# A triangular inverse inside a gated DeltaNet phase: the 16x16 diagonal blocks move from doubling on TensorE to a solve on VectorE by way of DRAM

## The chip, the cores and the metric

One NeuronCore of one Trainium2 chip runs the whole program. The metric is the device time of one execution in microseconds (us). The median of three runs of the kernel before is 3360.06 us.

## The reference, cut to what matters

The model is a backbone of four layers over 256 context and 512 latent tokens (T = 768) of width 1024. Layers 0 and 3 are bidirectional gated DeltaNet, layer 1 is a gated linear recurrence, layer 2 is windowed attention. In a DeltaNet layer each of 16 value heads, in each of two directions, solves a unit lower triangular system per chunk:

```python
kb = k * beta[..., None]
a_mat = jnp.where(strict, jnp.einsum("bhncd,bhnmd->bhncm", kb, k) * decay, 0.0)
t_mat = a_mat + jnp.eye(cs, dtype=f32)
sol = lax.linalg.triangular_solve(t_mat, rhs, left_side=True, lower=True, unit_diagonal=True)
...
v_new = u_i - w_i @ s
o_i = q_i @ s + qk_i @ v_new
s = s * d_i + k_i.T @ v_new
```

The kernel uses chunks of 128 tokens instead of 64, so one head has 6 chunks and needs the inverse of 6 matrices of 128x128 per direction.

## The kernel before, in words

**Phases.** The program runs a start phase, an adaLN phase and then, for each of the four layers, a mixer phase and an output phase, with a barrier between phases. The change lies in `gdn_phase` (line 625), which runs twice: for layer 0 and for layer 3 (the last, in which context outputs are skipped). VectorE is called DVE in the profile, TensorE is PE, ScalarE is ACT, GpSimd is POOL and the DMA-issuing SyncE is SP.

**Slots and positions.** A unit is one value head (16 per layer, `GU`), both directions together (`d` = 0 forward, 1 backward). The phase is a software pipeline over slots n = -2 to 16. In slot n the scan over chunks of unit n runs (`scan`), the inverse of unit m = n+1 is made (`levels`), and the projections and small products that later units need are filled in (`fill`, by the plan of `fill_plan`, line 546). A slot has 19 positions p = 0 to 18 (`POS`). Each engine is one program written by hand in order of p: on PE at every p first `levels`, then `scan`, then the fills that the plan puts there. An engine works strictly in its order, and every wait is a semaphore wait in front of an instruction.

**The inverse.** At p = 1 DVE makes `NAT[d]`, the negated strictly triangular part N for the 6 chunks, in f32 (line 1334: 128x768). ACT makes a bf16 copy `NATb` (line 1163). The inverse M and its transpose M^T are kept in bf16 in `Mb` and `MTb`, which POOL sets to the identity (lines 1447 and 1448). Then blocks are doubled in size, 1, 2, 4, ..., 64 (levels lv = 0 to 6, `LEVELS`):

- Level 0 is at p = 2: twelve 128x64 and two 128x384 matmuls (lines 961, 963), and four predicated copies on DVE (lines 1349, 1351) under the masks `env.m4`.
- Level lv from 1 on has two positions. At p = 2 lv + 1 PE multiplies NATb by half the columns of Mb (line 973, twelve matmuls 128x64) and ACT copies the product to `Xb` (line 1168). At p = 2 lv + 2 PE multiplies that by MTb, in both orientations (lines 984 and 986, 24 matmuls), and DVE writes it into Mb and MTb under the mask of the level, four copies of 128x384.
- So p = 3 to 8 hold levels 1 to 3, and p = 9 to 14 levels 4 to 6. At p = 15 to 18 one Newton step in split bf16 refines the inverse to `MT` (f32), which the next slot's scan uses.

POOL makes the low parts of N (lines 1451 to 1455) that the Newton step wants at p = 15. DVE and PE carry on the scan of unit n beside this: at p % 3 = 0 PE does line 1031 (k against the state) and DVE line 1380; at p % 3 = 1 PE does line 1039 and ACT copies; at p % 3 = 2 PE does lines 1046 to 1054 and DVE lines 1385 to 1397.

**SP's order in a slot** (line 836 on): the two `QD` loads of unit m (line 842, 384 KB each), the six small `load_el` DMAs (wait: fill E3 done), `load_x` (line 798; wait: fill X1 done), the store of `OT` to `scratch` (line 853), `load_v` (801) and `load_z` (804).

**Start of layer 0.** SP loads two pairs of tiny columns (lines 823 and 825) as soon as DVE has cleared `stat`; ACT waits for them before anything else.

## Time and profile before

| what | value |
|---|---|
| runs | 3359.83, 3360.06 and 3364.39 us, median 3360.06 |
| span of the profiled execution, first to last instruction | 3362.7 us |
| its own device time | not listed apart from the three above; all three lie within 2.9 us of its span |
| busy: PE / PEld / DVE / ACT / POOL | 3184.5 / 2066.8 / 1745.8 / 1475.9 / 637.6 us |
| PE busy, share of the span | 95% |
| mean granted TensorE clock | 0.978 of full speed |
| DMA, share of 16 engines | 21.7%, 216420 packets |
| the two DeltaNet phases | about 154 to 1290 us and 2246 to 3290 us |

Busy time is the time in which an engine has at least one instruction in flight. PE's matmuls overlap, so the mean of one (190 ns for a 128x64 matmul) is its latency and not its cost; the cost is read from how far the next one starts behind it. PEld is the load of weights, which overlaps with PE.

### The profile page before, as it was taken

To read this page: it belongs to the slowest core of one execution; us is meant where nothing else is said; L and a number is where in the kernel's file an instruction comes from. 1 tells how busy PE (TensorE), PEld (TensorE's weight loads), DVE (VectorE), ACT (ScalarE), POOL (GpSimd) and SP (SyncE) were. 2 spreads that over 40 slices of the span, in tenths; PEclk is the share of its full clock that TensorE was granted. 3 is DMA by queue.
4 is the path that set the end of the run, shared out by engine and by line. 5 is a ranking of instruction groups with operands and counts; after the bars stand their busy time and mean duration, and the time that the engine had idled before them with its cause. 6 is when DMAs were issued, how large, how long until landed. Compare 5 with 4: busy or idle time off the path is not lost. (4 is left out here: it accounts for less than half of the span.)

```text
span 3362.7 us, 57300 instructions
## 1 busy us (share of the span) xinstructions
PE 3184.5 (95%) x22569; PEld 2066.8 (61%) x22569; DVE 1745.8 (52%) x3567; ACT 1475.9 (44%) x3027; POOL 637.6 (19%) x524
## 2 busy tenths in 40 slices
PE   5779999999999999999999999897999999999998
PEld 2347777777777764455445555444676767767663
DVE  1146666666666652244433334244666766666642
ACT  3135545545545531156423445234455555555521
POOL 0013322322232220011001010002323232232300
PEclk9789999999999999999999999897999999999999
DMA  9811111111111127022311012001112111111135
GB/s 376 305 40 39 41 45 34 50 41 45 50 41 45 31 65 261 0 61 67 123 32 38 25 39 88 32 16 50 36 43 55 42 54 38 54 40 42 42 109 193
DMA packets 216679, 238.16 MB, mean 71 GB/s; under 512 B 19290, under 2 KB 159780, under 8 KB 216292
## 3 DMA queue, kind: packets, MB, share of 16 engines
q1 hardware_dynamic: 216420, 234.57, 21.7%
q8 instruction: 179, 2.93, 0.4%
q14 instruction: 80, 0.66, 0.1%
HBM read 214.87 MB, written 19.66 MB: 70 GB/s over the span
## 5 line engine op out<-in xcount | busy, mean ns | idle before, releaser
L917 PE MATMUL ps<-hT,W 128*128 128x512 f32 (+1 forms) x2656 | 1007.9, 507 | 2.9 <-DVEq L192 2.0
L917 PEld LDWEIGHTS ps<-hT,W 128*128 128x128 f32 x2656 | 467.6, 192 | 206.0 <-issue 164.9
L1349 DVE CAST_PREDICATED arena<-mask,ps 128x384 bf16<-128x384 uint32 x448 | 252.5, 564 | 242.1 <-PE ps L986 180.0
L1168 ACT CAST arena<-ps 128x384 bf16<-128x384 f32 x384 | 166.5, 479 | 339.4 <-PE ps L973 339.0
L2352 PE MATMUL ps<-arena 128*128 128x512 f32 x712 | 311.1, 595 | 2.7 <-SPq L192 2.5
L1351 DVE CAST_PREDICATED arena<-mask,ps 128x384 bf16<-128x384 uint32 x448 | 249.9, 558 | 0.0
L2352 PEld LDWEIGHTS ps<-arena 128*128 128x128 f32 x712 | 134.6, 191 | 167.4 <-issue 162.6
L1987 PE MATMUL ps<-hT,W 128*128 128x512 f32 (+1 forms) x608 | 218.2, 493 | 0.9 <-DMA W<-in_att_w_in 0.7
L1461 POOL TENSOR_TENSOR arena<-arena 128x768 f32<-128x768 f32 (+1 forms) x32 | 43.5, 1360 | 921.2 <-ACT arena L1204 921.2
L1324 DVE SCALAR_TENSOR_TENSOR arena<-arena,vec 128x770 f32<-128x770 f32 (+1 forms) x192 | 189.6, 988 | 6.8
L986 PEld LDWEIGHTS ps<-arena 128*128 128x128 bf16 x2304 | 147.1, 99 | 50.8 <-issue 45.7
L984 PEld LDWEIGHTS ps<-arena 128*128 128x128 bf16 x2304 | 153.8, 99 | 38.5 <-issue 27.5
L1186 ACT ACTIVATE arena<-ps,arena 128x128 f32<-128x128 f32 x320 | 117.9, 379 | 123.1 <-PE ps L1039 123.1
L984 PE MATMUL ps<-arena 128*128 128x64 bf16 x2304 | 166.2, 194 | 3.3 <-ACT arena L1168 3.3
L986 PE MATMUL ps<-arena 128*128 128x64 bf16 x2304 | 166.2, 194 | 0.0
L973 PEld LDWEIGHTS ps<-arena 128*128 128x128 bf16 x2304 | 97.0, 99 | 111.6 <-issue 64.9
L1477 POOL TENSOR_TENSOR arena<-arena 128x768 f32<-128x768 f32 (+1 forms) x32 | 49.2, 1537 | 586.6 <-DVE arena L1397 586.6
L1380 DVE SCALAR_TENSOR_TENSOR arena<-ps,arena 128x128 f32<-128x128 f32 x320 | 98.8, 344 | 112.8 <-PE ps L1031 110.4
L1387 DVE SCALAR_TENSOR_TENSOR arena<-arena,ps 128x128 f32<-128x128 f32 x256 | 86.4, 343 | 129.0 <-PE ps L1054 104.7
L2166 DVE TENSOR_REDUCE arena<-ps 128x1 f32<-128x256 f32 (+2 forms) x96 | 61.5, 641 | 164.0 <-PE ps L2026 102.8
L1987 PEld LDWEIGHTS ps<-hT,W 128*128 128x128 f32 x608 | 107.3, 190 | 63.7 <-issue 52.5
L1467 POOL TENSOR_TENSOR W<-W,arena 128x768 f32<-128x768 f32 (+1 forms) x64 | 97.3, 1541 | 227.2 <-DVE arena L1436 227.2
(290 smaller groups left out, 6105.9 us busy)
## 6 DMA issues: line engine op xcount, KB each, us to landing
arena<-in_ada_w SPq DMA_DIRECT2D x24, 2048.0 KB, 19.7
W<-in_gdn_w_in SPq DMA_DIRECT2D x95, 512.0 KB, 4.0
W<-decay_rows SPq DMA_DIRECT2D x64, 384.0 KB, 4.9
arena<-in_gdn_w_out SPq DMA_DIRECT2D x32, 512.0 KB, 10.3
W<-in_gdn_w_out SPq DMA_DIRECT2D x30, 512.0 KB, 3.4
arena<-gated SPq DMA_DIRECT2D x32, 384.0 KB, 8.2
gated<-arena SPq DMA_DIRECT2D x24, 384.0 KB, 2.4
W<-in_att_w_in SPq DMA_DIRECT2D x16, 512.0 KB, 4.0
```

Source lines behind the costliest of these rows:

```text
L917: mm = pe.matmul(ps[:, b, 0:t1 - t0], w[:, i, :], env.hT[:, i, t0:t1], start=(i == 0), stop=(i == KD - 1))
L984: pe.matmul(ps[:, 2 * d + 1, c * 64:(c + 1) * 64].rearrange("p (b s) -> p b s", s=s), MTb[d][:, c], xcol[:, c], start=True, stop=True)
L986: mm = pe.matmul(ps[:, 2 * d, c * 64:(c + 1) * 64].rearrange("p (b s) -> p b s", s=s), Xb[d][:, c], tcol[:, c], start=True, stop=True)
L1168: act.copy(half_cols(Xb[d], s, d), ps[:, 2 * d, 0:384].rearrange("p (c b s) -> p c b s", c=NT, s=s)).then_inc(*inxe.up(m, lv, d))
L1186: act.activation(v.VK[:, d], ps[:, 4 + d, P:2 * P], ACT.Copy, scale=sc_col(KDEC, c, m, d)).then_inc(*rve.up(m, s, d, "k"))
L1324: dve.scalar_tensor_tensor(acc[:, lo:CONVW], pad[:, lo + w:w + CONVW], col(w), acc[:, lo:CONVW], ALU.mult, ALU.add).then_inc(*sig.up(key, w))
L1349: dve.copy_predicated(half_cols(Mb[d], s, d), wide(env.m4[:, d, lv]), src_m).then_inc(*inm.up(m, lv, d, "m"))
L1351: dve.copy_predicated(half_cols(MTb[d], s, 1 - d), wide(env.m4[:, 1 - d, lv]), src_t).then_inc(*inm.up(m, lv, d, "t"))
L1380: dve.scalar_tensor_tensor(v.R[:, d], ps[:, 4 + d, 0:P], sc_col(NEG, c, m, d), v.vtok[:, c], ALU.mult, ALU.add).then_inc(*rr.up(m, s, d))
L1467: pool.tensor_tensor(qd, qd, v.q[:, LO:T], ALU.mult).then_inc(*qdd.up(m, d))
L1987: mm = pe.matmul(ps[:, b, 0:t1 - t0], w[:, i, :], env.hT[:, i, t0:t1], start=(i == 0), stop=(i == KD - 1))
L2352: return pe.matmul(ps[:, bank(n) + i, :], g_at(k)[:, t * P:(t + 1) * P], w_at(k)[:, i * 512:(i + 1) * 512], start=(k == first), stop=(k == ...
```

## The change

**Constants.** `FIRST_LEVEL` = 4, `BLK` = 16, `NBLK` = 48 (6 chunks x 8 blocks), `PITCH` = 129 and `SOLVE_AT` are new. The masks of levels 0 to 3 are gone. New DRAM tensors are `nat` (f32) and `inv` (bf16), with 129 rows per chunk, so that the 48 diagonal blocks of a direction lie at one stride. New tiles in SBUF are `turned`, `blk`, `prod` and `diagb`.

**What it does.** At p = 1 DVE also transposes `NAT[1]` in 32x32 blocks to `turned`. SP writes NAT[0] and `turned` to DRAM (`blocks_out`) and reads the diagonal blocks back as one 16x16 block per partition, 96 partitions. DVE inverts them at p = 4, 5 and 6, after its scan work of these positions, with 14 steps of one multiplication and one addition, each behind a wait on the one before, and then copies rows and columns to bf16. SP writes these into the blocks of `inv` in DRAM (four DMAs), waits, and reads whole matrices back into Mb and MTb (four DMAs), whose other elements were zeroed once in DRAM at the start of layer 0. Levels 0 to 3 on PE, ACT and DVE are gone. PE's level 4 at p = 9 waits for the last of these DMAs.

```diff
+FIRST_LEVEL = 4
+SOLVE_AT = {4: (1, 6), 5: (6, 11), 6: (11, BLK - 1)}
...
+        def blocks(dram):
+            return dram.rearrange("c p n -> (c p n)").rearrange("(k x) -> k x", k=NBLK)[:, 0:BLK * P].rearrange("k (r n) -> k r n", n=P)[:, :, 0:BLK]
+        def rows(dram):
+            return dram[:, 0:P, :].rearrange("c p n -> p c n")
+        def blocks_out(m):
+            sp.wait_ge(natd.sem, natd.at(m, 0))
+            sp.dma_start(rows(a["nat"][0]), NAT[0]).then_inc(*nat_out.up(m, 0))
+            sp.wait_ge(turned.sem, turned.at(m))
+            sp.dma_start(rows(a["nat"][1]), v.turned).then_inc(*nat_out.up(m, 1))
+            sp.wait_ge(nat_out.sem, nat_out.at(m, 1))
+            for d in BOTH:
+                sp.dma_start(v.blk[NBLK * d:NBLK * (d + 1)], blocks(a["nat"][d])).then_inc(*blk_in.up(m, d))
+        def blocks_in(m):
+            sp.wait_ge(diag_in.sem, diag_in.at(m - 1, 1, 1))
+            sp.wait_ge(solved.sem, solved.at(m, "cols"))
+            for k in range(2):
+                for d in BOTH:
+                    sp.dma_start(blocks(a["inv"][k, d]), v.diagb[NBLK * d:NBLK * (d + 1), k ^ 1 ^ d]).then_inc(*diag_out.up(m, k, d))
+            sp.wait_ge(diag_out.sem, diag_out.at(m, 1, 1))
+            sp.wait_ge(rf.sem, rf.at(m - 1, "t3", 1))
+            for k, t in enumerate((Mb, MTb)):
+                for d in BOTH:
+                    sp.dma_start(t[d], rows(a["inv"][k, d])).then_inc(*diag_in.up(m, k, d))
...
         if l:
             ahead(sp)
+        else:
+            sp.wait_ge(t_set.sem, t_set.at("xb0"))
+            for k in range(2):
+                for d in BOTH:
+                    sp.dma_start(rows(a["inv"][k, d]), Xb[0]).then_inc(*cleared.up(k, d))
+            sp.wait_ge(cleared.sem, cleared.at(1, 1))
...
+            if m in U:
+                blocks_out(m)
             if 0 <= m and m + 1 < GU:
                 sp.wait_ge(ad.sem, ad.at(n, "E3"))
                 load_el(m + 1)
             if n + 1 in TILES:
                 sp.wait_ge(ad.sem, ad.at(n, "X1"))
                 load_x(n + 1)
+            if m in U:
+                blocks_in(m)
...
         def levels(m, p, sides=BOTH):
+            if p < 2 * FIRST_LEVEL + 1:
+                return
+            if p < 15 and p % 2:
                 lv = (p - 1) // 2
                 for d in BOTH:
-                    pe.wait_ge(inm.sem, inm.at(m, lv - 1, d, "t"))
+                    if lv == FIRST_LEVEL:
+                        pe.wait_ge(natb.sem, natb.at(m, d))
+                        pe.wait_ge(mtf.sem, mtf.at(m - 1, d))
+                        pe.wait_ge(diag_in.sem, diag_in.at(m, 1, 1))
+                    else:
+                        pe.wait_ge(inm.sem, inm.at(m, lv - 1, d, "t"))
...
+                dve.transpose(flat(v.turned), flat(NAT[1])).then_inc(*turned.up(m))
+            elif p < 2 * FIRST_LEVEL + 2:
+                return
...
+        blk, prod = v.blk[0:2 * NBLK], v.prod[0:2 * NBLK]
+        def solve(m, lo, hi):
+            if lo == 1:
+                dve.wait_ge(blk_in.sem, blk_in.at(m, 1))
+                dve.memset(flat(blk)[:, ::BLK + 1], 1.0).then_inc(*solved.up(m, "one"))
+            for t in range(lo, hi):
+                left = blk[:, 0:t, t:t + 1].broadcast_to([2 * NBLK, t, BLK - 1 - t])
+                row = blk[:, t:t + 1, t + 1:BLK].broadcast_to([2 * NBLK, t, BLK - 1 - t])
+                out, part = blk[:, 0:t, t + 1:BLK], prod[:, 0:t, t + 1:BLK]
+                if t > 1:
+                    dve.wait_ge(solved.sem, solved.at(m, (t - 1, "add")))
+                dve.tensor_tensor(part, left, row, ALU.mult).then_inc(*solved.up(m, (t, "mul")))
+                dve.wait_ge(solved.sem, solved.at(m, (t, "mul")))
+                dve.tensor_tensor(out, out, part, ALU.add).then_inc(*solved.up(m, (t, "add")))
+            if hi == BLK - 1:
+                dve.tensor_copy(v.diagb[0:2 * NBLK, 0], blk).then_inc(*solved.up(m, "rows"))
+                dve.tensor_copy(v.diagb[0:2 * NBLK, 1], blk.rearrange("p a b -> p b a")).then_inc(*solved.up(m, "cols"))
...
                 if n in U and 2 <= p <= 17 and p % 3 != 1:
                     scan(n, p)
+                if p in SOLVE_AT and m in U:
+                    solve(m, *SOLVE_AT[p])
...
                 for d in BOTH:
-                    pool.wait_ge(rf.sem, rf.at(m - 1, "t3", d))
-                    pool.tensor_copy(Mb[d], idb).then_inc(*minit.up(m, d, "m"))
-                    pool.tensor_copy(MTb[d], idb).then_inc(*minit.up(m, d, "t"))
-                for d in BOTH:
                     pool.wait_ge(natb.sem, natb.at(m, d))
+                    pool.wait_ge(rf.sem, rf.at(m - 1, "r0", d))
+                    if d == 0:
+                        pool.wait_ge(nat_out.sem, nat_out.at(m, 1))
+                    else:
+                        pool.wait_ge(turned.sem, turned.at(m))
                     pool.tensor_tensor(NAT[d], NAT[d], NATb[d], ALU.subtract).then_inc(*nlo.up(m, d, "rest"))
```

Some semaphores of the other two mixer phases are now shared with those of this one; their waits are the same.

## Rows read from the trace of the kernel before

**Rows 1.** The page: busy time of each engine over the span.
```profile
PE 3184.5 (95%) x22569; PEld 2066.8 (61%) x22569; DVE 1745.8 (52%) x3567; ACT 1475.9 (44%) x3027; POOL 637.6 (19%) x524
```

**Rows 2.** Stretches of layer 0: window, length, busy (count) PE, PEld, DVE, ACT, POOL, clock, DMA, GB/s.
```profile
596.13:661.30 65.17, 65.17 (x591) 47.94 (x590) 40.80 (x82) 34.09 (x73) 18.84 (x16) 1.00 0.16 44
601.37:602.07 0.70, 0.70 (x16) 0.62 (x14) 0.05 (x1) 0.00 (x0) 0.64 (x2) 1.00 0.00 0
604.68:605.03 0.35, 0.35 (x13) 0.35 (x12) 0.09 (x1) 0.00 (x0) 0.35 (x1) 1.00 0.00 0
607.28:608.00 0.72, 0.72 (x26) 0.72 (x24) 0.05 (x1) 0.52 (x1) 0.72 (x1) 1.00 0.00 0
```

**Rows 3.** Timeline, layer 0, one slot: start, length, engine, line.
```profile
596.13 0.96 DVE L1334 TENSOR_TENSOR arena<-arena 128x768 f32<-128x768 f32 x1 [2.63 <-issue]
614.64 0.57 PE L1031 MATMUL ps<-arena 128*128 128x128 f32 x3
623.75 0.51 PE L973 MATMUL ps<-arena 128*128 128x64 bf16 x12
```

**Rows 4.** The same, layer 0, the next slot, then the first unit and the last.
```profile
661.30 0.96 DVE L1334 TENSOR_TENSOR arena<-arena 128x768 f32<-128x768 f32 x1 [2.71 <-issue]
689.37 0.51 PE L973 MATMUL ps<-arena 128*128 128x64 bf16 x12
...
224.69 0.96 DVE L1334 TENSOR_TENSOR arena<-arena 128x768 f32<-128x768 f32 x1 [4.33 <-ACT arena L1125]
244.46 0.50 PE L973 MATMUL ps<-arena 128*128 128x64 bf16 x6 [3.16 <-DVE arena L1351]
...
1181.65 0.96 DVE L1334 TENSOR_TENSOR arena<-arena 128x768 f32<-128x768 f32 x1 [2.71 <-issue]
1206.02 0.46 PE L973 MATMUL ps<-arena 128*128 128x64 bf16 x10
```

**Rows 5.** The same in layer 3, two slots that repeat.
```profile
2530.82 0.96 DVE L1334 TENSOR_TENSOR arena<-arena 128x768 f32<-128x768 f32 x1 [2.62 <-issue]
2553.60 0.51 PE L973 MATMUL ps<-arena 128*128 128x64 bf16 x12
2588.59 0.96 DVE L1334 TENSOR_TENSOR arena<-arena 128x768 f32<-128x768 f32 x1 [2.71 <-issue]
2613.08 0.51 PE L973 MATMUL ps<-arena 128*128 128x64 bf16 x12
```

**Rows 6.** DMA issues of the whole span: tiles, count, KB each, median us to landing.
```profile
arena<-in_lru_w_ri SPq DMA_DIRECT2D x16, 64.0 KB, 2.0
decay_split<-arena SPq DMA_DIRECT2D x24, 24.0 KB, 1.6
```

**Rows 7.** The DMA view of 607 to 612 us, in which one load (line 798) runs.
```profile
q1 hardware_dynamic: 1040, 0.52, 37.2%
W<-in_gdn_w_in SPq DMA_DIRECT2D x1, 512.0 KB, 3.9
```

**Rows 8.** The DMA view of 194 to 200 us, stores of rows of 1536 bytes.
```profile
q1 hardware_dynamic: 369, 0.33, 22.3%
```

**Rows 9.** DVE groups of the whole span: line, shapes, count, busy us, mean ns, idle before.
```profile
L2172 DVE TENSOR_TENSOR arena<-arena 128x4 f32<-128x4 f32 x24 | 3.9, 163 | 0.8
L2137 DVE CAST arena<-cst 128x256 bf16<-128x256 f32 x1 | 0.3, 295 | 0.2 <-ACTq L192 0.2
```

**Rows 10.** Stretches around the start of layer 3, columns as in rows 2.
```profile
2266.00:2272.00 6.00, 0.00 (x0) 0.00 (x0) 5.29 (x5) 0.69 (x2) 0.00 (x0) 0.82 0.01 1
2272.00:2276.00 4.00, 3.61 (x9) 2.35 (x10) 3.83 (x6) 0.88 (x2) 0.00 (x0) 0.50 0.00 0
```

**Rows 11.** Timeline of the start of layer 0: column loads, memsets, first waiting reader.
```profile
160.15 0.70 DVE L1259 MEMSET arena<- 128x768 bf16 x1
178.35 1.26 DVE L1273 TENSOR_SCALAR arena<-ps,stat 128x256 f32<-128x256 f32 x2 [13.94 <-PE ps L476]
```

More of the change, by code:

```diff
@@ L74, in shape_constants @@
     cst = np.concatenate([ident, ones, upper, lower, cap_f, cap_b, perm, cos, sin, band], axis=1)
-    mask = np.zeros((P, 2, LEVELS, P // 2), np.uint32)
-    for lv in range(LEVELS):
+    mask = np.zeros((P, 2, LEVELS - FIRST_LEVEL, P // 2), np.uint32)
+    for lv in range(FIRST_LEVEL, LEVELS):
         blk = r >> lv
@@ L164, in build @@
         env.band = env.cst[:, 7 * P + 2 * SEQ:]
-        env.m4 = env.mask[:].rearrange("p (two l c) -> p two l c", two=2, l=LEVELS)
+        env.m4 = env.mask[:].rearrange("p (two l c) -> p two l c", two=2, l=LEVELS - FIRST_LEVEL)
         env.held = ctx.enter_context(nc.semaphore("held"))
@@ L953, in levels @@
         def levels(m, p, sides=BOTH):
-            if p == 2:
-                for d in BOTH:
-                    pe.wait_ge(natb.sem, natb.at(m, d))
-                    pe.wait_ge(mtf.sem, mtf.at(m - 1, d))
-                    icol = env.identb[:].rearrange("p (b two s) -> p b two s", two=2, s=1)[:, :, d, :]
-                    for c in range(NT):
-                        pe.matmul(ps[:, 2 * d, c * 64:(c + 1) * 64].rearrange("p (b s) -> p b s", s=1),
-                                  NATb[d][:, c], icol, start=True, stop=True)
-                    mm = pe.matmul(ps[:, 2 * d + 1, 0:384], env.identb[:],
-                                   NATb[d].rearrange("p c (b two) -> p (c b) two", two=2)[:, :, 1 - d], start=True, stop=True)
-                    mm.then_inc(*inx.up(m, 0, d))
-            elif p < 15 and p % 2:
+            if p < 2 * FIRST_LEVEL + 1:
+                return
+            if p < 15 and p % 2:
                 lv = (p - 1) // 2
@@ L1506, in lru_phase @@
     lama = Sig(env, "lru_lam_act", 1)
-    wu = seq("w_u", per(*one), 16)
-    wz = seq("w_z", per(*one), 16)
+    wu = Seq(env, "gdn_w_x", per(*one), 16)
+    wz = Seq(env, "gdn_w_z", per(*one), 16)
     wg = seq("w_g", per(*four), 16)
-    st = seq("st", per(*one), 16)
+    st = Seq(env, "gdn_st", per(*one), 16)
     ud = seq("u_done", per(*one))
@@ L1519, in lru_phase @@
     sq = seq("root", per(*two))
-    cv = seq("conv", per(*four))
+    cv = Seq(env, "gdn_convv", per(*four))
     iu = seq("iu", per(*[(d, i) for d in range(2) for i in range(2)]))
@@ L1523, in lru_phase @@
     scn = seq("scan", per((0,), (1,), (2,)))
-    og = seq("og", per(*two))
+    og = Seq(env, "gdn_og", per(*two))
     U0 = D
@@ L1846, in att_phase @@
     cst = seq("cst", [(k,) for k in ("band", "dup0", "dup1", "pdup0", "pdup1")])
-    wkv = seq("w_kv", [(g, i) for g in G for i in range(2)], 16)
-    wq = seq("w_q", [(g, u) for g in G for u in range(2)], 16)
+    wkv = Seq(env, "gdn_w_v", [(g, i) for g in G for i in range(2)], 16)
+    wq = Seq(env, "gdn_w_x", [(g, u) for g in G for u in range(2)], 16)
     wz = [seq("w_z", [(g,) for g in G], 16), Seq(env, "gdn_w_z", [(g,) for g in G], 16)]
-    st = seq("st", [(g,) for g in G], 16)
-    ad = seq("fill_done", order)
-    aev = seq("fill_act", [key for key in order if key[1] not in on_dve])
+    st = Seq(env, "gdn_st", [(g,) for g in G], 16)
+    ad = Seq(env, "gdn_fill_done", order)
+    aev = Seq(env, "gdn_fill_kept", [key for key in order if key[1] not in on_dve])
     dev = seq("fill_dve", [key for key in order if key[1] in on_dve])
```

52 lines of the change are left out of this document (31 added, 21 removed).

## The prediction, made before the changed kernel was run

> **What bounds the kernel now.** I read first the page's busy times: PE is busy for 3184.5 of 3362.7 us [rows 1], so the end is set by how much PE has to do and by what it waits for. Then a stretch of one slot: between two makings of N, 65.17 us, PE is busy for 65.17 us [rows 2]. DVE has 24 us of idle time in the same slot, ACT 31, POOL 46, and the DMA engines are used to 0.16. A DeltaNet slot is therefore a closed train of PE work: what leaves PE shortens it one to one, and any wait in front of a PE instruction lengthens it one to one, since PE has no hole into which the wait could fall. That makes two questions: how much leaves PE, and when what PE now waits for at position 9 is there.
>
> **What leaves PE.** Level 0 is one stretch of 0.70 us, line 973 of a level 0.35 us, lines 984 and 986 of a level 0.72 us [rows 2]. Levels 0 to 3 are 0.70 + 3 x (0.35 + 0.72) = 3.91 us a unit, and 125 us in 32 units. If PE never waited, the time would be 3235 us. The six ACT copies and sixteen DVE copies (about 0.56 us each) of a unit, and four POOL copies, leave engines that have idle time; they are worth nothing by themselves.
>
> **What PE waits for instead.** I put T = 0 where DVE starts to make N (line 1334), and follow the new chain to the last load of MTb.
>
> - N of both directions: 0.96 us apart, so ready at 1.92 [rows 3]. The transpose of NAT[1] is not in the trace. It lies between the 0.3 us of a 256-wide copy [rows 9] and twice the 0.96 us of a 768-wide f32 operation; I take 0.96, the row of the same size. Ready at 3.0.
> - DMAs. The loads of 64 KB land after 2.0 us, the stores of 24 KB after 1.6 us [rows 6]. These are mostly latency. A load of 512 KB lands after 3.9 us, and while it runs 1040 packets keep 16 engines busy for 37.2% of 5 us: 28.6 ns a packet and engine [rows 7]. With 64 packets per engine that is 1.8 us on top of 2.1 us of latency. So a group of transfers costs 1.6 us (store) or 2.1 us (load) plus 28.6 ns per packet of each engine, plus 0.1 us for SP to wake. No row shows packets of 64 or 32 bytes. I take the same 28.6 ns, from the 512-byte packets, the nearest in size. Bounds: nothing at all for the packet, and 58 ns (369 packets at 22.3% of 6 us [rows 8]).
> - NAT out: rows of 512 bytes, 768 packets, 48 per engine: 1.6 + 1.4 = 3.0. The first of the two is under way beforehand. Landed at 6.1.
> - Blocks in: 2 DMAs x 48 blocks x 16 rows of 64 bytes = 1536 packets, 96 per engine: 2.1 + 2.75. Landed at 11.05. The six `load_el` DMAs are queued behind these on SP, as are `load_x` and, behind the second half, the store of OT and the loads of V and Z: all are wanted in the next slot or later and cost nothing, unless the chain takes most of a slot.
> - The solve: 28 operations. A 128x4 one takes 163 ns with 33 ns of idle time at the wait (0.8 us in 24) [rows 9], a 768-wide one 960, so about 191 ns plus 1.04 ns per element beyond a few. The elements are the sum of t(15 - t) = 560, twice: 28 x 0.191 + 1.2 = 6.5 us, in parts of 2.3 (p = 4), 2.5 (p = 5) and 1.8 (p = 6), and 0.7 for the two copies, of which the plain one is 0.3 [rows 9]. DVE is held at p = 4 until the blocks are in, and its scan work of p = 5 (1.2 us) and p = 6 (0.6 us) is queued behind; PE waits for that, but only before the same wait at p = 9, so it isn't counted twice. 11.1 + 2.3 + 1.2 + 2.5 + 0.6 + 1.8 + 0.7 = 20.2.
> - A second gate on this: the last part comes after the scan work of p = 6, which wants PE's line 1031. That is at T = 18.5 [rows 3], less the 2.84 us of PE work gone before it, 15.7; 0.5 for the matmuls, 0.6, 1.8 and 0.7 make 19.3. So even with free transfers in front the solve isn't done before 19.3 in layer 0.
> - Rows and columns out: 4 DMAs x 768 rows of 32 bytes = 3072 packets, 192 per engine: 0.1 + 1.6 + 5.5. Landed at 27.4.
> - Mb and MTb in: 4 x 768 rows of 256 bytes, again 192 per engine: 0.1 + 2.1 + 5.5. Landed at **35.1**.
>
> The Trainium skill, "DMA: Bandwidth & Descriptors", Specifications, wants at least 512 bytes in a transfer for line rate and says that below it the engine does a read-modify-write. No run here shows that; it speaks against this change, and what it would do is a rival below.
>
> **Against when PE wanted it.** Before, line 973 of level 4 started at T = 27.62 and 28.07 in the two slots that alternate in layer 0 [rows 3, 4], on average 27.85, and at 22.78 and 24.49 in layer 3, 23.64 [rows 5]. That work now starts at 35.1: 7.25 us later in layer 0 and 11.46 in layer 3 (this is net of the 3.91 us that left). 14 units of each: 101.5 + 160.4 us. The first unit has no scan beside it, so its chain ends at 33.3, against 19.8 before: 13.5. The last has 24.4 before: 10.7 [rows 4]. For the first and last unit of layer 3, 2 us more each, an estimate. Together 52.4 us. Sum: **+314 us**.
>
> **The clock.** PE would now stand idle for 11 us a slot in layer 0 and 15 in layer 3. At the start of layer 3 PE is idle for 6 us and the granted clock falls to half; it is still 0.50 for the next 4 us, of which PE is busy for 3.6 [rows 10], and after that it is full again. Those 4 us at 1.2 GHz do the work of 2 us at 2.4. I add 2 us for each of 32 units, 64 us. Bounds: nothing, and twice that.
>
> **Small edits.** The mask shrinks by 256 KB in the start phase: under 1 us. At the start of layer 0 SP first writes zeros, from the memset at 160.15 on: 1.6 + 5.5 us and then the two column pairs, so the columns land near 175; their readers wait for PE until 178.35 [rows 11]. That costs nothing; the cover is some 3 us, and each us beyond it would cost one, once. POOL loses four copies and starts the low parts earlier; they are wanted at p = 15, so nothing.
>
> Total: +314 + 64 = +378 us. The sum is made against the profiled execution, whose span is 3362.7 us; the median 3360.06 is 0.1% from it. Prediction 3360 + 378 = **3738 us**.
>
> **Rivals.**
>
> - *The clock stays up.* The same chain, but PE finds 2.4 GHz after each wait. For it: after idle gaps of 2 to 3 us the clock held in most places. Against: 6 us were enough to lose it [rows 10]. Time 3674. Chance 0.13.
> - *Small packets cost more than large ones*, up to the 58 ns of rows 8. The 528 packets per engine in the chain then add 15.5 us a unit, 497 us: about 4235. For it: no row has stores of 32 bytes, and rows 8 are the only stores to DRAM of this kind. Against: rows 8 also holds idle latency of short queues. The read-modify-write rule of the Trainium skill ("DMA: Bandwidth & Descriptors", Specifications) would be a reason for such a price. Chance 0.2.
> - *Small packets cost half*, 14.3 ns: the chain is 7.5 us shorter (6.4 in layer 0, because of the gate at p = 6), 225 us less: 3513. Chance 0.1.
> - *Faster: the chain fits.* Place: the eight DMAs between solve and level 4. If packets cost nothing, four stores take 1.6 us and three issues of 0.3, four loads 2.0 and the same: 5.3 us with SP's waking. Level 4 would start at 24.6 in layer 0 and about 21.9 in layer 3: 3.25 and 1.7 us earlier than before, some -68 us in all, 3292. It decides from below about 10 ns a packet, a third of what rows 7 show. For it: nothing but that no row has small packets. It can't give the full 125 us, as the gate at p = 6 stays. Chance 0.07.
> - *It doesn't do what it says:* the wait at p = 9 would be no wait, if level 4 could run ahead. It can't; the wait is in PE's own order. No chance of its own.
>
> **Numbers.** The forecast (28.6 ns, clock lost) has 0.5, and 3738 is its time; its own range, with packets from 22 to 36 ns, is 3630 to 3870. All slower cases together have 0.93. The range that leaves out no more than 2 in 10 goes from 3480, just below the case of half the price, to 4050, about 47 ns a packet. A measurement can tell 0.2% (7 us) from no change. Faster by more: 0.06. Within: 0.02. Slower: 0.92.
>
> **What would show it.** In the changed kernel's profile: (1) lines 961 and 963 gone and half of 973, 984, 986 left; (2) PE idle in front of level 4's line 973, ended by a DMA on `diag_blocks`, some 11 us in layer 0 and 15 in layer 3; (3) the slot length 72 to 75 us in layer 0 against 65.17; (4) the DVE solve about 6.5 us a unit, with blocks landing near T = 11; (5) small packets of about 28.6 ns, four stores in 7 us, four loads in 8 us; (6) clock 0.5 for some 4 us after each wait. The prediction is wrong if the last load lands before T = 24 (layer 0) or 20 (layer 3), or if PE shows busy all through p = 9; it is right by the wrong step if the wait is ended at the blocks' way in or the solve and not at the DMAs behind it.

## The result and the profile after

The changed kernel takes 3582.24 us (median of four runs, 3574.42 to 3583.65) against 3359.94 for the kernel before on the same chip: ratio 1.0649 [1.0632, 1.0665], so 222 us slower. The prediction was 3738, range 3480 to 4050. The sign, the mechanism and the range held, and the size of the loss was forecast 1.7 times too large: 378 us against 222. The profiled execution has a span of 3572.6 us, 209.9 more than the one before, and all sums below are against that.

The page of the changed kernel: busy line and packets, then four groups (line, engine, operation, tiles, count | busy us, mean ns | idle before, and what ended it) and one kind of DMA (count, KB each, median us to landing).

```profile
PE 3140.4 (88%) x18665; PEld 1991.6 (56%) x18665; DVE 1844.5 (52%) x4079; ACT 1396.4 (39%) x2835; POOL 534.9 (15%) x396
DMA packets 520844, 294.85 MB, mean 83 GB/s; under 512 B 274330, under 2 KB 464100, under 8 KB 520484
L1022 PE MATMUL ps<-arena 128*128 128x64 bf16 x1152 | 60.0, 209 | 221.8 <-DMA arena<-diag_blocks 219.0
L1430 DVE TENSOR_TENSOR arena<-arena 96x14 f32<-96x14 f32 (+6 forms) x448 | 189.3, 423 | 15.4
L1428 DVE TENSOR_TENSOR arena<-arena 96x14 f32<-96x14 f32 (+6 forms) x448 | 131.0, 292 | 45.1 <-issue 32.8
L1524 POOL TENSOR_TENSOR arena<-arena 128x768 f32<-128x768 f32 x64 | 105.1, 1642 | 333.1 <-DMA nat_rows<-arena 333.1
arena<-diag_blocks SPq DMA_DIRECT2D x128, 192.0 KB, 3.1
```

PE has 3904 matmuls fewer than in [rows 1], and is busy for 44 us less, not for 125. Part of the rest came back as matmuls at a lower clock (below); how all of it divides was not worked out. Its idle time grew from 178 to 432 us. 219 us of that stand in front of line 1022, the first matmul of level 4 (973 in the kernel before), and a DMA on `diag_blocks` ends every one of the 32 waits; the waits of the first unit of each layer are 20.9 and 24.3 us long. The second new wait is at p = 6, where the scan's k times state waits for VectorE: 48.6 us in 15 places, all in layer 3. It stands in front of the wait at level 4 in the same slot.

One slot of layer 0, to be held against [rows 3]. T = 0 is 836.67. Timeline of the changed kernel by engine: start, length, engine, line.

```profile
836.67 2.04 DVE L1383 TENSOR_TENSOR arena<-arena 128x768 f32<-128x768 f32 x2 [2.71 <-issue]
838.74 0.98 DVE L1386 STREAM_TRANSPOSE arena<-arena 128x768 f32<-128x768 f32 x1
...
845.21 1.53 DVE L1428 TENSOR_TENSOR arena<-arena 96x14 f32<-96x14 f32 x1 [0.51 <-issue]
...
846.77 1.56 DVE L1430 TENSOR_TENSOR arena<-arena 96x14 f32<-96x14 f32 x1
...
849.54 1.53 DVE L1430 TENSOR_TENSOR arena<-arena 96x36 f32<-96x36 f32 x1
...
857.27 0.18 DVE L1430 TENSOR_TENSOR arena<-arena 96x14 f32<-96x14 f32 x1
...
857.69 0.37 DVE L1435 CAST arena<-arena 96x256 bf16<-96x256 f32 x1
...
845.07 1.64 POOL L1528 TENSOR_TENSOR arena<-arena 128x768 bf16<-128x768 f32 x1
846.67 1.64 POOL L1524 TENSOR_TENSOR arena<-arena 128x768 f32<-128x768 f32 x1
...
849.32 1.70 POOL L1528 TENSOR_TENSOR arena<-arena 128x768 bf16<-128x768 f32 x1
...
842.32 0.90 SPq L846 DMA_DIRECT2D arena<-nat_rows  x2
...
858.13 2.03 SPq L854 DMA_DIRECT2D diag_blocks<-arena  x4
861.81 2.14 SPq L859 DMA_DIRECT2D arena<-diag_blocks  x4
...
866.97 0.80 PE L1022 MATMUL ps<-arena 128*128 128x64 bf16 x12 [5.86 <-DMA arena<-diag_blocks]
```

The chain in T: N 0 to 2.0, transpose to 3.05, blocks asked for at 5.65, in by 8.5, solved at 21.4, four stores issued from 21.46, four loads from 25.14, level 4 at 30.30. Before, level 4 started at 27.85. The slot is 69.8 us long. In layer 3 the solve ends at 20.95, level 4 starts at about 29.8 (before 23.64) and a slot takes 66.6 us (before 58.7).

The same slot in stretches: window, length, busy (count) of PE, PEld, DVE, ACT and POOL, granted clock, DMA share, GB/s.

```profile
863.00:866.00 3.00, 0.00 (x0) 0.00 (x0) 0.00 (x0) 0.00 (x0) 0.00 (x0) 0.94 1.08 243
866.00:868.00 2.00, 1.03 (x14) 1.06 (x15) 0.00 (x0) 0.52 (x2) 0.00 (x0) 0.50 0.09 19
868.00:870.00 2.00, 2.00 (x6) 1.24 (x6) 1.54 (x3) 1.97 (x4) 0.00 (x0) 0.50 0.03 8
870.00:872.00 2.00, 2.00 (x4) 0.51 (x3) 1.05 (x2) 0.59 (x2) 1.33 (x1) 0.50 0.03 11
872.00:874.00 2.00, 2.00 (x31) 1.76 (x30) 1.12 (x3) 0.58 (x3) 2.00 (x2) 0.88 0.46 186
874.00:876.00 2.00, 2.00 (x22) 1.57 (x21) 0.83 (x2) 1.41 (x5) 1.96 (x2) 1.00 0.10 18
```

For 3 us no compute engine does anything while the DMA engines are full. Then PE runs at 0.50, that is 1.2 GHz, from 867 to 872, and it is back at 2.4 GHz after 874. From level 4 to the end of the slot PE now needs 69.8 - 30.3 = 39.5 us; before it was 65.17 - 27.62 = 37.55. On average over the slots of layer 0 it is 39.3 against 37.1, 2.1 us more, and in layer 3 36.8 against 35.1.

The DMA view of the same transfers, first the stores (858 to 861.8), then the loads (861.8 to 867).

```profile
q1 hardware_dynamic: 3136, 0.10, 40.5%
...
q1 hardware_dynamic: 3136, 0.79, 66.9%
```

3136 packets are 196 per engine. The stores of 32 bytes take 0.405 x 3.8 / 196 = 7.9 ns each, the loads of 256 bytes 0.669 x 5.2 / 196 = 17.8 ns. The four stores are paced by their issue (2.03 us) and the 2.2 us to landing of the last. While the loads run, the DMA engines are full.

### The profile page after: what moved, and what is told of

The parts are those of the page before. It is cut to its first block and busy times, and to the rows that moved or that the text cites. A ratio compares the mean times of both kernels' runs of the same rounds, so it can differ in the third digit from the quotient of the medians.

```text
span 3572.6 us, 49748 instructions
## 1 busy us (share of the span) xinstructions
PE 3140.4 (88%) x18665; PEld 1991.6 (56%) x18665; DVE 1844.5 (52%) x4079; ACT 1396.4 (39%) x2835; POOL 534.9 (15%) x396
## 5 line engine op out<-in xcount | busy, mean ns | idle before, releaser
L970 PE MATMUL ps<-hT,W 128*128 128x512 f32 (+1 forms) x2656 | 1069.5, 533 | 4.2 <-DVEq L196 2.0
L970 PEld LDWEIGHTS ps<-hT,W 128*128 128x128 f32 x2656 | 495.4, 204 | 232.4 <-issue 186.1
L1022 PE MATMUL ps<-arena 128*128 128x64 bf16 x1152 | 60.0, 209 | 221.8 <-DMA arena<-diag_blocks 219.0
L2425 PEld LDWEIGHTS ps<-arena 128*128 128x128 f32 x712 | 133.9, 190 | 166.1 <-issue 161.7
L1217 ACT CAST arena<-ps 128x384 bf16<-128x384 f32 x192 | 82.7, 480 | 368.0 <-PE ps L1022 367.6
L2060 PE MATMUL ps<-hT,W 128*128 128x512 f32 (+1 forms) x608 | 218.2, 493 | 1.0 <-DMA W<-in_att_w_in 0.8
L1022 PEld LDWEIGHTS ps<-arena 128*128 128x128 bf16 x1152 | 53.3, 108 | 275.4 <-issue 266.5
L1430 DVE TENSOR_TENSOR arena<-arena 96x14 f32<-96x14 f32 (+6 forms) x448 | 189.3, 423 | 15.4
L1080 PE MATMUL ps<-arena 128*128 128x128 f32 x640 | 131.3, 333 | 54.9 <-DVE arena L1458 48.6
L1398 DVE CAST_PREDICATED arena<-mask,ps 128x384 bf16<-128x384 uint32 x192 | 106.2, 553 | 111.9 <-PE ps L1035 111.9
L1080 PEld LDWEIGHTS ps<-arena 128*128 128x128 f32 x640 | 105.2, 224 | 92.2 <-DVE arena L1458 58.0
L1524 POOL TENSOR_TENSOR arena<-arena 128x768 f32<-128x768 f32 x64 | 105.1, 1642 | 333.1 <-DMA nat_rows<-arena 333.1
L1428 DVE TENSOR_TENSOR arena<-arena 96x14 f32<-96x14 f32 (+6 forms) x448 | 131.0, 292 | 45.1 <-issue 32.8
L2239 DVE TENSOR_REDUCE arena<-ps 128x1 f32<-128x256 f32 (+2 forms) x96 | 61.6, 642 | 161.9 <-PE ps L2099 100.7
L2060 PEld LDWEIGHTS ps<-hT,W 128*128 128x128 f32 x608 | 107.3, 190 | 63.9 <-issue 52.6
L1550 POOL TENSOR_TENSOR arena<-arena 128x768 f32<-128x768 f32 (+1 forms) x32 | 49.2, 1536 | 623.7 <-DVE arena L1468 623.7
L1088 PEld LDWEIGHTS ps<-arena 128*128 128x128 f32 x768 | 112.2, 197 | 44.2 <-issue 22.7
```

Source lines behind the costliest of these rows:

```text
L970: mm = pe.matmul(ps[:, b, 0:t1 - t0], w[:, i, :], env.hT[:, i, t0:t1], start=(i == 0), stop=(i == KD - 1))
L1022: mm = pe.matmul(ps[:, 2 * d, c * 64:(c + 1) * 64].rearrange("p (b s) -> p b s", s=s), NATb[d][:, c], mcol[:, c], start=True, stop=True)
L1080: pe.matmul(ps[:, 4 + d, 0:P], v.kS[:, cols(c)], v.S[:, d], start=True, stop=True).then_inc(*rks.up(m, s, d))
L1088: pe.matmul(ps[:, 4 + d, P:2 * P], MT[d][:, c], v.R[:, d] if s else v.vtok[:, c], start=True, stop=True).then_inc(*rv.up(m, s, d))
L1398: dve.copy_predicated(half_cols(Mb[d], s, d), wide(env.m4[:, d, lv - FIRST_LEVEL]), src_m).then_inc(*inm.up(m, lv, d, "m"))
L1428: dve.tensor_tensor(part, left, row, ALU.mult).then_inc(*solved.up(m, (t, "mul")))
```

## The experiments

Medians of two to eleven runs, and ratios to the kernel before run beside each (its medians were 3360.9 to 3364.7, so a comparison between two experiments carries some 4 us from that alone):

| run | median us | ratio, interval |
|---|---|---|
| e1_floor | 3197.9 | 0.9503 [0.9462, 0.9544] |
| e2_pool_late | 3479.9 | 1.0341 [1.0297, 1.0384] |
| e3_warm | 3662.7 | 1.0884 [1.0828, 1.094] |
| e4_dup_out | 3693.3 | 1.0975 [1.0929, 1.102] |
| e5_warm6 | 3531.4 | 1.0507 [1.0484, 1.053] |
| e6_split | 3407.7 | 1.0139 [1.0111, 1.0166] |
| e7_early4 | 3369.2 | 1.0019 [1.0004, 1.0035] |
| e8_all | 3378.1 | 1.0041 [1.0027, 1.0054] |
| e9_late2 | 3362.1 | 0.9999 [0.9990, 1.0008] |
| e10_late2_one | 3405.9 | 1.0132 [1.0116, 1.0147] |
| e11_late2_cold | 3332.9 | 0.9910 [0.9896, 0.9923] |
| e12_mixed | 3352.3 | 0.9962 [0.9950, 0.9974] |

### What the change could give at most

e1_floor is the kernel before without levels 0 to 3 on PE, ACT and DVE, and without anything in their place. It leaves out the inverse of the diagonal blocks (the identity stands for it), and N is scaled by 0.001 so that the numbers stay small.

```diff
+            if p < 9:
+                return
...
-                dve.tensor_scalar(v.offneg, env.ident, -1.0, None, ALU.add)
+                dve.tensor_scalar(v.offneg, env.ident, -1.0, 0.001, ALU.add, ALU.mult)
```

> The kernel before with levels 0 to 3 left out on TensorE, ScalarE and VectorE, and nothing in their place: level 4 starts from the identity that GpSimd writes (N is scaled by 0.001 so that numbers stay finite; the output is not the reference's). It prices what leaves TensorE. If a slot is a closed train of TensorE work, as I hold, each unit gives back 3.9 us and the time is 3360 - 125 = 3235 us, within 15. Rival: TensorE's own later waits (the chains through ScalarE and VectorE at positions 9 to 18) come closer and eat part of it: 3280 or more.

Measured 3197.9, a gain of 162 us from 3359.94 (165 from the 3362.8 measured beside it), not 125. The slots give 4.35 us each in layer 0 (60.7 against 65.05) and 5.2 in layer 3 (53.5 against 58.7), and the two first units, which have no scan beside them, 8 us each. Waits of PE between the levels explain little of what goes beyond 3.91 us: in layer 0 PE is busy for 909.0 of 909.2 us before, so there is no wait to lose; in layer 3 idle time falls by 0.4 us a slot, and in the two first units together from 22.4 to 21.2 us. The rest is busy time, and why it is more than the rows of levels 0 to 3 add up to was not traced. So the new path costs 3582.2 - 3197.9 = 384 us, of which 162 are paid for.

### GpSimd in the way of the solve

The timeline above has operations of 96x14 elements of 1.53 us where others of the same shape take 0.18, and the long ones end when an operation of POOL ends: at 846.74, 848.33 and 851.07 us, against 846.71, 848.31 and 851.02. Over the whole trace 129 of the 896 operations of the solve take more than 0.3 us; 125 of them end within 0.06 us of the end of one of GpSimd's operations on the low parts. None of the other 767 begins more than 0.05 us into one of these and ends before it is over. e2_pool_late lets GpSimd make the low parts of N after the solve:

```diff
+                pool.wait_ge(solved.sem, solved.at(m, "cols"))
                 for d in BOTH:
                     pool.wait_ge(natb.sem, natb.at(m, d))
```

> The changed kernel, in which GpSimd starts the low parts of N only when the solve on VectorE is done. In the changed kernel the first operations of the solve take 0.7 to 1.5 us instead of 0.2, and GpSimd's full-width f32 operations of 1.6 us run just then. Theory: the two engines hold each other up, 4.3 us a unit. Then the solve's operations all take about 0.2 us, level 4 starts 1.9 us earlier in layer 0 (the scan work of position 6 holds the last part) and 3.3 us earlier in layer 3, some 80 us in all: 3500. Rival: the slow operations come from something else (freshly loaded tile, first use), then nothing changes: 3580.

Measured 3479.9, 102 us less than the changed kernel. Groups of e2_pool_late:

```profile
L1430 DVE TENSOR_TENSOR arena<-arena 96x14 f32<-96x14 f32 (+6 forms) x448 | 88.2, 197 | 15.4
L1428 DVE TENSOR_TENSOR arena<-arena 96x14 f32<-96x14 f32 (+6 forms) x448 | 86.9, 194 | 42.9 <-issue 30.7
```

The 28 operations of a unit now take (88.2 + 86.9) / 32 = 5.5 us instead of (189.3 + 131.0) / 32 = 10.0. The solve ends at T = 19.82 in layer 0, where the scan work of p = 6 holds its last part, and at 16.2 to 17.9 in layer 3, where it holds it less; 1.6 and 4 us earlier than before the edit. This is shown: nothing but the place of GpSimd's work was changed, and the rival, that a freshly loaded tile makes the first operations slow, fell with it.

### The clock, priced

e3_warm puts matmuls of 128x512 on data that is there in front of the wait at p = 9, whose results nobody reads; 13 in e3_warm, 6 in e5_warm6.

```diff
+                if lv == FIRST_LEVEL:
+                    for d in BOTH:
+                        pe.wait_ge(natb.sem, natb.at(m, d))
+                        pe.wait_ge(mtf.sem, mtf.at(m - 1, d))
+                    for _ in range(13):
+                        pe.matmul(ps[:, 0, :], env.ones, env.hT[:, 0, 0:512], start=True, stop=True)
```

> The changed kernel with 13 f32 matmuls of 128x512 (5.6 us) on a free PSUM bank in front of the wait at position 9, results never read. Theory: part of the loss is TensorE's clock, which falls to 1.2 GHz in the idle time of 6 us and stays there for about 5 us after it. Then the clock stays at 2.4 GHz, the wait still ends at the same time after N, and the slot gets 2 to 2.7 us shorter: 60 to 80 us in all, 3510. Rival: the clock costs nothing because what follows waits for other engines anyway: 3580, or up to 20 us more where the matmuls overshoot.

3662.7, far from the 3510 expected. There were too many: an f32 matmul shows as two passes, 26 of them in 11.3 us (timeline of e3_warm):

```profile
885.16 11.32 PE L1018 MATMUL ps<-hT,cst 128*128 128x512 f32 x26
```

They end 5 us after the data is there. As a measure of the clock the run still serves. Windows of e3_warm, just behind the matmuls and then the whole slot (which ends at 933.17):

```profile
896.00:900.00 4.00, 4.00 (x49) 2.63 (x47) 2.79 (x5) 3.09 (x5) 0.12 (x1) 1.00 0.00 0
860.90:933.50 72.60, 72.48 (x492) 48.65 (x491) 45.55 (x99) 31.24 (x65) 15.39 (x10) 1.00 0.26 64
```

The clock stays at full speed, and from level 4 (T = 35.4) to the end of the slot it takes 37.1 us on average in layer 0, what it was before the change. So the 2.1 us are the clock's. With six:

> e3 again with the right dose: one f32 matmul of 512 columns is two passes of 0.43 us, so 13 of them took 11.2 us and not 5.6; here 6 take 5.2 us, less than the idle time of 5.8 us. Theory (the clock costs 2.1 us a slot: from level 4 to the end a slot takes 39.3 us in the changed kernel, 37.2 before and in e3): level 4 starts when it did, T = 30.2, the clock is 1.0 after it, and the slots get 2.1 us shorter, some 60 us in all: 3520. Rival: a short rest of the wait or the loss elsewhere brings the clock down anyway: 3570 or more.

3531.4, within 12 us of what was expected, 51 us less than the changed kernel. From level 4 to the end a slot now takes 37.1 us in layer 0 and 35.0 in layer 3, 2.1 and 1.8 us less than in the changed kernel; in 28 slots that is 55 us. Level 4 itself starts 0.3 us later than there. The price of the clock is thus 50 to 60 us, and the 2 us in each of 32 units of the prediction, 64, are near it.

### The stores, doubled

e4_dup_out repeats the four stores to a spare tensor before the loads.

```diff
...
+            for k in range(2):
+                for d in BOTH:
+                    sp.dma_start(blocks(a["spare"][k, d]), v.diagb[NBLK * d:NBLK * (d + 1), k ^ 1 ^ d]).then_inc(*again.up(m, k, d))
+            sp.wait_ge(again.sem, again.at(m, 1, 1))
...
```

> The changed kernel with the four stores of 32-byte rows done a second time, into a spare tensor in DRAM, between the stores and the loads of Mb and MTb. It prices four such stores and shows whether the chain sets the end one to one. The first four take 3.7 us from the first issue to the first load behind them. Theory: each slot gets 3.7 us longer (less only where the wait was not the last thing), 32 x 3.7 = 118 us: 3700. Rival: another engine or the clock sets the slot, then less than half of it: below 3640.

3693.3: 111 us more, 3.47 us for each of 32 units. SP's timeline in e4_dup_out has the second group of stores 3.68 us behind the first, as the loads in the changed kernel are, and the loads 3.65 us behind that:

```profile
891.62 2.03 SPq L855 DMA_DIRECT2D diag_blocks<-arena  x4
895.30 2.02 SPq L859 DMA_DIRECT2D spare_blocks<-arena  x4
898.95 2.13 SPq L864 DMA_DIRECT2D arena<-diag_blocks  x4
```

A us more in this chain was thus 0.95 us more of the kernel (3.47 of 3.65), and four such stores are worth 3.7 us, not the 7.2 of the prediction.

### Shortening the chain

e6_split is e2_pool_late, with semaphores of their own for Mb and for MTb: the loads of Mb wait only for the first two stores, line 1022 waits for Mb alone, and the matmuls of p = 10 for MTb.

```diff
-            sp.wait_ge(diag_out.sem, diag_out.at(m, 1, 1))
             sp.wait_ge(rf.sem, rf.at(m - 1, "t3", 1))
             for k, t in enumerate((Mb, MTb)):
+                sp.wait_ge(diag_out[k].sem, diag_out[k].at(m, 1))
                 for d in BOTH:
-                    sp.dma_start(t[d], rows(a["inv"][k, d])).then_inc(*diag_in.up(m, k, d))
+                    sp.dma_start(t[d], rows(a["inv"][k, d])).then_inc(*diag_in[k].up(m, d))
...
-                        pe.wait_ge(diag_in.sem, diag_in.at(m, 1, 1))
+                        pe.wait_ge(diag_in[0].sem, diag_in[0].at(m, 1))
...
+                if lv == FIRST_LEVEL:
+                    pe.wait_ge(diag_in[1].sem, diag_in[1].at(m, 1))
```

> e2 (GpSimd late), and Mb and MTb apart: SP loads Mb as soon as Mb's two stores are in DRAM, level 4 at position 9 waits only for Mb and position 10 for MTb, which it alone reads. Theory: level 4 starts some 2 to 2.5 us earlier than in e2 (28.8 in layer 0, 26.3 in layer 3, after the start of N) and every slot is shorter by that: 60 to 80 us under e2's 3480, 3410. Rival: the stores and loads share one queue, so Mb's load lands hardly earlier than before: 3460 or more.

3407.7 as expected: 72 us less than e2_pool_late, 2.3 us a unit. Level 4 starts at T = 25.7 to 27.2 in layer 0, 26.2 on average, against 28.6 in e2_pool_late. e7_early4 is e2_pool_late with the whole solve at p = 4 (`SOLVE_AT = {4: (1, BLK - 1)}`), without the split.

> e2 with the whole solve at position 4 instead of 4, 5 and 6. Theory: it is done at 8.5 + 6.5 + 0.7 = 15.7 after the start of N, against 19.8 (layer 0) and 17.2 (layer 3) in e2, level 4 starts at about 24.8 in both layers, but the scan work of positions 5 and 6 waits for the solve and holds TensorE up at position 6: level 4 not before 25. Gain 3.8 us a slot in layer 0 and 1.2 in layer 3, some 70 us: 3410. Rival: the scan's delay is worth as much as the earlier solve: 3480.

3369.2, better than the 3410 expected. The solve ends at 15.3 to 15.9 in most slots. The waits of PE in e7_early4:

```profile
PE ps L1022 <- DMA arena<-diag_blocks: 59.4, 19, 19.3
PE ps L1080 <- DVE arena L1458: 52.0, 15, 4.8
```

The wait at level 4 fell from 214.8 us in e2_pool_late to 59.4, in 19 places instead of 32; 36 us of it are the two first units. The wait at p = 6 is 52.0 us, again in layer 3 alone (48.6 in the changed kernel).

### Everything together, and a wait that took its place

e8_all has GpSimd late, the solve in two parts (`{4: (1, 10), 5: (10, 15)}`), the split, single DMAs for both directions where the layout lets them be one, and 12 warm matmuls in a first unit, 4 in the units of layer 3.

> All of it: GpSimd late, the solve at positions 4 (9 steps) and 5 (5 steps), Mb and MTb apart and each one load, the blocks in one load of 96 partitions, and four f32 matmuls of 512 columns (3.4 us) in front of the wait in layer 3 and twelve in the first unit, to keep the clock. Level 4 is due at 23.5 in layer 0 and 17.9 or 19.6 in layer 3 (e1). I expect it at 23.5 in both, so no stall in layer 0 and 4 to 5.5 in layer 3: about 3320, 1.2% faster than the kernel before. Rival: the eight DMAs' issue and latency do not shrink, level 4 at 26: 3400.

3378.1 instead of 3320. PE's waits in e8_all:

```profile
PE ps L1087 <- DVE arena L1474: 31.1, 19, 2.6
...
PE ps L1027 <- DMA arena<-diag_blocks: 14.8, 7, 7.4
```

The chain had been made short enough: level 4 (line 1027) hardly waits, 14.8 us in all, and starts at T = 22.6 to 24.3 in layer 0, not at the rival's 26. Yet the slots of layer 0 took 61.6 to 66.1 us. The wait is now behind it, at the scan's p = 9 (line 1087), for copies that DVE makes after the convolution of p = 7. DVE and POOL in e8_all:

```profile
814.00 2.05 DVE L1377 TENSOR_SCALAR arena<-arena,vec 128x770 f32<-128x770 f32 x1
816.09 6.10 DVE L1380 SCALAR_TENSOR_TENSOR arena<-arena,vec 128x770 f32<-128x770 f32 x3
...
813.64 1.99 POOL L1533 TENSOR_TENSOR arena<-arena 128x768 f32<-128x768 f32 x1 [21.21 <-DVE arena L1443]
```

The low parts, moved out of the solve's way, now run beside the convolution, and it takes 8.15 us. Both engines lose: GpSimd's operations of 1.64 us take up to 2.47 there. And the hole of 2.3 us costs the clock (windows of e8_all):

```profile
820.00:824.00 4.00, 1.71 (x17) 1.59 (x16) 3.46 (x7) 3.08 (x5) 3.86 (x3) 0.81 0.18 41
824.00:828.00 4.00, 4.00 (x33) 2.27 (x33) 3.16 (x5) 0.26 (x1) 3.04 (x3) 0.76 0.20 78
```

e9_late2 moves GpSimd's low parts once more, behind its own squares; the 13 lines move as they are.

```diff
+            if n in TILES:
+                ...
+                pool.tensor_tensor(v.sq[:, lo:T], t[:, lo:T], t[:, lo:T], ALU.mult).then_inc(*sqx.up(n))
             if m in U:
                 pool.wait_ge(solved.sem, solved.at(m, "cols"))
...
-            if n in TILES:
-                ...
-                pool.tensor_tensor(v.sq[:, lo:T], t[:, lo:T], t[:, lo:T], ALU.mult).then_inc(*sqx.up(n))
```

> Edit against e8_all: GpSimd makes the low parts of N behind its own squares (of position 7 to 9) instead of in front of them, so they no longer run beside VectorE's convolution of position 7. Nothing else. Theory A (what ate the gain of e8_all is that collision: its convolution took 8.15 us where the same four operations take 3.74 alone, so the copies that the scan's k times state of position 9 waits for came 4.4 us late and PE idled 2.3 us and lost its clock for some 6 us): the wait on VectorE in front of that line falls from 31 us in all to below 10, slots of layer 0 go from 63.2-65.7 to about 62, and the time from 3378 to about 3320. Rival B (the copies are late because the solve itself holds VectorE at positions 4 and 5, GpSimd has no part in it): the convolution still takes 8 us or the wait stays at some 30 us, time 3378 within 8. Rival C: the low parts come too late for the Newton step at position 15: a wait on GpSimd appears there, time above 3378.

The convolution takes 3.75 us again (timeline of e9_late2), the wait at p = 9 for line 1474 is gone, and the slots of layer 0 are 60.4 to 62.3 us long, as theory A has it.

```profile
728.40 0.61 DVE L1377 TENSOR_SCALAR arena<-arena,vec 128x770 f32<-128x770 f32 x1
729.05 3.14 DVE L1380 SCALAR_TENSOR_TENSOR arena<-arena,vec 128x770 f32<-128x770 f32 x3
```

But the time is 3362.1, neither A's 3320 nor above 3378, as C has it. C's place is right: in front of the Newton step at p = 15 PE waits 45.9 us, 24 times (9.4 in e8_all), mostly in layer 3 and in the first units. But it waits for VectorE, not for GpSimd, as a slot of layer 3 of e11_late2_cold shows, engine by engine:

```profile
2598.28 1.64 POOL L1537 TENSOR_TENSOR arena<-arena 128x768 bf16<-128x768 f32 x1
2599.88 3.54 POOL L1543 TENSOR_TENSOR W<-W,arena 128x512 f32<-128x512 f32 x2
...
2598.54 1.79 DVE L1371 TENSOR_SCALAR arena<-arena,vec 128x770 f32<-128x770 f32 x1
2600.37 4.92 DVE L1374 SCALAR_TENSOR_TENSOR arena<-arena,vec 128x770 f32<-128x770 f32 x3
...
2606.28 0.40 PE L1046 MATMUL ps<-arena 128*128 128x128 bf16 x4 [1.66 <-DVE arena L1401]
```

The last low part (line 1537) is done at 2599.9, 6.4 us before the Newton step. But GpSimd's work, the last low part and what follows it, now lies beside the second convolution, that of p = 13, which takes 6.7 us instead of 3.75; level 6's copies are queued behind it on VectorE, and PE waits for them. The same collision in its third place.

> Edit against e9_late2: the whole solve at position 4 instead of parts at 4 and 5. Blocks are solved 1.5 to 2 us earlier; the scan's copies of position 5, which PE wants at position 6, come that much later. In layer 3, where the slot is shorter, the inverse is what is late (level 4 at T = 23 to 24 against 19 without it), in layer 0 it is not. Theory A (the wait at position 9 decides in layer 3, and nothing is lost in layer 0): 5 to 20 us faster than e9_late2. Rival B (PE waits at position 6 for the scan's copies, as it did for 52 us in all in e7_early4): 10 to 30 us slower than e9_late2.

3405.9: B, and stronger than put. The wait at p = 6 comes back (48.8 us, 15 times, all in layer 3), and slots of layer 3 are 60.6 to 66.3 us, where e9_late2 has 58.8 to 63.4. An earlier solve is no gain where the scan's copies are queued behind it.

> Edit against e9_late2: no matmuls in front of the wait at position 9 (they were 12 in the first unit of a layer and 4 in the units of layer 3, 0.87 us each, so 24 + 3.5 x 15 = 63 us of PE in all, most of it in time in which PE would wait anyway). Theory A (they pay where PE waits over 4 us and are a loss where it waits less): in layer 3 the wait is some 4 us, so it comes out even, within 15 us of e9_late2. Rival B (the clock is lost in layer 3 after each wait and costs 2 us a unit, as after the waits of the changed kernel): 15 to 30 us slower than e9_late2. Rival C (the matmuls delay level 4 and were a plain loss): 15 us or more faster.

3332.9, 29 us faster than e9_late2: C. (The matmuls left out add up to 24 + 60 = 84 of 0.87 us, 73 us, not the 63 of the expectation.) In layer 3, level 4 starts at T = 21.8 to 22.6 without the warm matmuls and at 23.0 to 25.5 with them, and pairs of slots take 117 us instead of 120. Windows of a slot of layer 0 and one of layer 3 in e11_late2_cold:

```profile
772.26:834.52 62.26, 60.58 (x463) 43.45 (x462) 44.76 (x99) 30.86 (x65) 16.29 (x10) 1.00 0.30 75
...
2506.56:2564.16 57.60, 51.94 (x423) 36.84 (x422) 38.07 (x93) 28.70 (x58) 13.47 (x11) 1.00 0.31 78
```

In the second one level 4 waits 2.0 us, and the clock is 1.00 all the same. So it is in ten of the fourteen full slots of layer 3, and the other four show 0.97: warming had little to buy there. This version is faster than both kernels: 30 us (0.9%) under the one before. That is little, but clear of the noise (0.9896 to 0.9923).

> Edit against e11_late2_cold: GpSimd's low parts of N stand behind its squares only in layer 0 (units 1 to 15); in layer 3 and in the first unit of a layer they are in front of them, as in e8_all, behind the solve. Theory A (in layer 3 the low parts came too late for the Newton step: PE waited 29 us there at position 15, against some 9 in e8_all): that wait falls to about 9 us, the time from 3333 to about 3315. Rival B (in layer 3 too the convolution of position 7 then runs beside GpSimd and delays the copies that position 9 wants, for the level 4 wait is already down to 1 to 2 us there): the gain is given back, 3333 within 5, or slower, with a wait on VectorE in front of the scan's k times state in layer 3.

3352.3: B. Its waits in layer 3, the Newton step's and the new one:

```profile
PE ps L1081 <- DVE arena L1468: 24.4, 14, 2.5
...
PE ps L1046 <- DVE arena L1401: 8.6, 9, 1.5
```

The Newton wait fell from 29.2 to 8.6 us, as meant, and line 1081 waits 24.4 us for the copies after the convolution, which it did not in e11_late2_cold; slots of layer 3 average 60.7 us against 58.6. In the first unit of each layer, which has no scan beside it, the same edit was a gain: 52.0 us against 56.7 in layer 0, 51.4 against 55.1 in layer 3. The low parts in front of the squares in these two units and behind them everywhere else would, as an estimate from these slots, give some 8 us more than e11_late2_cold; it was not run. GpSimd's 8 us of full-width work have found no free place in the slot: beside the solve, beside the convolution of p = 7 or beside that of p = 13. The last is the cheapest of the three.

## Why the prediction was right, and which terms were off

Right was the frame: PE is a closed train, and what counts is when the last load lands against when level 4 had started. In order:

- **What leaves PE.** 3.91 us a unit was put; the run without anything in its place gives 4.35 (layer 0), 5.2 (layer 3) and 8 in first units, 162 us instead of 125. I added up the stretches of the levels themselves, and what leaves PE is more than these; idle time between the levels is only a small part of the difference (above), and what the rest is stays open.
- **N, transpose, NAT out.** T = 3.0 put, 3.05 measured. NAT out landed at 6.1 put, 5.6 measured.
- **Blocks in.** 11.05 put, 8.5 measured: the packets of 64 bytes took about 12 ns (1590 packets at 38.9% from 842.3 to 845.3 us), not 28.6. This is the term that was mis-sized, here and below. For packets of 512 bytes the price held: 26.6 ns for the NAT stores.
- **The solve.** 6.5 us for the 28 operations put; 5.5 without disturbance, 10.0 in the changed kernel. This was the second error, in the other direction: a term put at nothing. I wrote that POOL "starts the low parts earlier; they are wanted at p = 15, so nothing", and looked for who waits for them, not for what they run beside. It cost 102 us. The gate at p = 6 (19.3 put) is confirmed: 19.82 in e2_pool_late, in layer 0.
- **Out and in.** 7.2 us put for the stores, 3.7 measured; 7.7 for the loads, 5.2 measured. The blocks came 2.5 us earlier than put, but the disturbed solve ended 1.2 us later; so 35.1 + 1.2 - 3.5 - 2.5 = 30.3, and level 4 started at T = 30.3 in the slot shown. The rival with half the price, 14.3 ns, was nearer by its packets: 12.8 on average over both kinds. Its time of 3513 lacks the collision; e2_pool_late, without it, ran in 3479.9.
- **The clock.** 2 us a unit put, 2.1 measured in layer 0 and 1.7 in layer 3; PE works for 5 us at half speed, 4 put. Right.
- **The sum again, with what was measured.** In the profiles level 4 starts 2.5 us later in layer 0 and 6.2 in layer 3, and the clock adds 2.1 and 1.7: 14 x 4.6 + 14 x 7.9 = 175. The first unit of each layer takes 11.0 and 10.7 us more, the stretch from the last unit of layer 0 to the first of layer 3 3.5, what follows the start of the last unit of layer 3 10.6, and the stretch before the first unit 1.1 less. Together that is the 209.9 of the spans.
- **The signs.** (1) came: 1152 matmuls are left at line 1022 of 2304. (2) came with 5.6 to 6.4 us in layer 0 and 4.7 to 7.7 in layer 3, not 11 and 15; (3) 67.9 to 70.8 us, not 72 to 75; (4) and (5) are the terms above; (6) came.
- **The range.** That 3582 lies well inside it is in part luck. The packets were priced too high and the collision at nothing, and the two errors pull in opposite directions: without the collision the change ran in 3479.9, on the lower edge of the range.
- **The rivals.** "The clock stays up" fell: 0.50 in the windows, and full speed when PE is kept busy gives 51 us back. What I put down for it, that the clock held after idle gaps of 2 to 3 us in most places, was a wrong reading: in the trace before, twelve such gaps of PE begin at full clock, and after ten of them it is at 0.50 within 5 us. "Small packets cost more than large ones" fell: the 32-byte stores took 7.9 ns a packet, less than any other kind in this case. Rows 8, from which the 58 ns came, do not hold rows of 1536 bytes alone; 188 of their 370 packets are under 512 bytes. The rule of the Trainium skill ("DMA: Bandwidth & Descriptors", Specifications) is that a transfer needs at least 512 bytes for line rate. The trace agrees: 32 bytes in 7.9 ns are 4 bytes a ns, 512 bytes in 28.6 ns [rows 7] are 18. A small packet is dear by the byte, but not dearer by the packet, and the rival needed the second. "The chain fits" fell for the change as it is, though at 7.9 ns the stores were under the 10 ns from which I had it decide; the loads at 17.8, the issues and the collision were not. It was true of a reordered version: e11_late2_cold.

## What to carry to other kernels

Price small DMAs by issue time and by packets of their own size (8 ns at 32 bytes and 18 at 256 in this case), not by the packets of large ones, and split a chain of them so that the first consumer waits only for what it reads. When work is taken off the bottleneck engine and put into a chain, the end is set by that chain's latency against the old start of its consumer; and when other work is thereby free to start earlier, ask what it will now run beside, not only who waits for it. If the change costs, move the disturbing work before giving the change up: here 6.5% slower became 0.9% faster without one operation of the solve being changed.
